# A new program order for a two-layer hybrid backbone step: segments placed by each engine's needs

**Profile.** One profiled execution on the slowest core, in us unless ns is written; L12 is line 12 of the kernel. 1 busy time (PEld: TensorE's weight loads), 2 busy tenths in 40 slices (PEclk: granted clock), 3 DMA queues, 4 the chain that ended last, 5 costly groups with the idle time before them and its releaser, 6 DMA issues.

```text
span 3670.2 us, 40266 instructions
## 1 busy us (share of the span) xinstructions
PE 2599.2 (71%) x14508; PEld 1660.2 (45%) x14508; DVE 1873.3 (51%) x4858; ACT 477.1 (13%) x1269; POOL 1682.8 (46%) x1540
## 2 busy tenths in 40 slices
PE   8888577878974657766667785787799461656277
PEld 6687455545873524343454154654479450000011
DVE  1334987414368547444576068732254778644701
ACT  2312012311100211110001001131111010000000
POOL 0000377352015535545454647853300467777764
PEclk8898778899987758777779987898999786865599
DMA  9666699798578999978899988996756899999997
GB/s 351 243 238 239 247 347 376 273 344 315 226 267 327 394 413 385 385 304 332 337 352 365 364 302 330 385 349 256 309 196 239 332 359 368 362 366 368 335 373 291
DMA packets 280417, 1187.82 MB, mean 324 GB/s; under 512 B 33000, under 2 KB 36104, under 8 KB 235164
## 3 DMA queue, kind: packets, MB, share of 16 engines
q0 software_dynamic: 221184, 805.40, 58.2%
q1 hardware_dynamic: 51576, 369.79, 25.8%
q10 hardware_dynamic: 7460, 10.06, 0.7%
HBM read 1181.15 MB, written 3.94 MB: 323 GB/s over the span
## 4 chain that ended last, share of the span: by engine, by line
PE 31%; POOL 27%; DVE 13%; DMA 13%; issue 12%; another core or an unknown queue 2%; ACT 2%; ACTq 1%; SPq 0%; DVEq 0%; POOLq 0%
POOL rows L2269 27%; PE bank L951 7%; PE bank L928 6%; DMA rows<-in_peer_u,picked 5%; DMA rows<-in_peer_v,picked 5%; PE bank L1249 4%; PE bank L954 3%; PE bank L1207 3%; DVE rows L2201 2%; PE bank L1181 2%; DMA ring<-in_blocks 2%; PE bank L875 1%; PE bank L885 1%; PE bank L917 1%
## 5 line engine op out<-in xcount | busy, mean ns | idle before, releaser
L2269 POOL DMA_INDIRECT rows<-in_peer_u,picked x768 | 915.2, 1192 | 1368.7 <-DVE picked L2201 404.7
L2201 DVE CUSTOM_DVE_ANT_0 rows<-rows,h 128x1024 f32<-128x1024 f32 x768 | 921.9, 1224 | 464.7 <-DMA rows<-in_peer_u,picked 441.6
L2269 POOL DMA_INDIRECT rows<-in_peer_v,picked x768 | 767.4, 999 | 594.4 <-PE bank L1249 315.9
L1249 PE MATMUL bank<-rows,spread 128*32 128x512 f32 x3072 | 752.7, 689 | 343.8 <-DMA rows<-in_peer_v,picked 288.5
L1249 PEld LDWEIGHTS bank<-rows,spread 128*32 128x32 f32 x3072 | 109.9, 115 | 928.4 <-DMA rows<-in_peer_v,picked 700.3
L928 PE MATMUL bank<-ring,hT 128*128 128x256 f32 x1920 | 478.8, 410 | 8.7 <-ACT hT L1345 8.6
L951 PE MATMUL bank<-hT,ring 128*128 128x128 f32 x2944 | 396.8, 291 | 101.2 <-DVE arena L1861 67.4
L951 PEld LDWEIGHTS bank<-hT,ring 128*128 128x128 f32 x2944 | 377.0, 206 | 124.1 <-issue 103.5
L928 PEld LDWEIGHTS bank<-ring,hT 128*128 128x128 f32 x1920 | 391.9, 208 | 77.7 <-ACT hT L1345 9.5
L954 PE MATMUL bank<-arena,ring 128*128 128x128 f32 x1440 | 197.9, 282 | 2.3 <-issue 2.3
L1861 DVE TENSOR_TENSOR arena<-bank,arena 128x128 f32<-128x128 f32 x192 | 55.7, 290 | 268.5 <-ACT arena L1403 262.7
(11 more groups left out here) (248 smaller groups left out, 2221.7 us busy)
## 6 DMA issues: line engine op xcount, KB each, us to landing
ring<-in_blocks SPq DMA_DIRECT2D x326, 1024.0 KB
rows<-in_blocks SPq DMA_DIRECT2D x22, 1024.0 KB, 6.7
rows<-in_peer_u,picked POOLq DMA_INDIRECT x768
rows<-in_peer_v,picked POOLq DMA_INDIRECT x768
arena<-in_keys ACTq DMA_DIRECT2D x4, 1024.0 KB, 8.0
out<-x SPq DMA_DIRECT2D x3, 512.0 KB
states<-in_states ACTq DMA_DIRECT2D x2, 520.0 KB
x<-in_x_sample SPq DMA_DIRECT2D x1, 1024.0 KB, 20.6
```

Source lines behind the costliest of these rows:

```text
L1249: last = pe.matmul(bank[EXPERT_BANKS[hf]][at:at + 32, :], spread_w[:, w0:w0 + 32], r[:, hf * 512:(hf + 1) * 512], start=c == 0, stop=c == 31)
L2201: row_used(v.tensor_tensor_reduce(out=r, in0=r, in1=h2[:, local(t), :], scale=1.0, scalar=0.0, op0=ALU.mult, op1=ALU.add, accum_out=act2[: ...
L2269: g.indirect_dma_start(row[m % ROWS], None, flat[kind], bass.IndirectOffsetOnAxis(ap=at, axis=0))\
```

**Timings so far.**

| | before |
|---|---|
| time, median of 3 | 3680.67 us (3671.41 to 3683.25) |
| the profiled execution's own time, and its span | 3671.99 us, 3670.2 us |
| TensorE matmul, weight load | 2599.2 us (71%), 1660.2 us (45%) |
| VectorE | 1873.3 us (51%) |
| ScalarE | 477.1 us (13%) |
| GpSimd | 1682.8 us (46%) |
| gathers (queue 0), weight blocks and other loads (queue 1) | 805.40 MB, 369.79 MB; 58.2%, 25.8% of the DMA engines' span |
| mean DMA rate | 324 GB/s |
| chain that ended last | PE 31%, POOL 27%, DVE 13%, DMA 13%, issue 12% |

**Reference program.**

```python
h = x * (1.0 + sc1) + sh1
(aq, ak, av, bu, bv, cq, ck, cv, co, cg, dq, dk, dv, gates) = jnp.split(h @ lp['w_in'], IN_SPLIT_POINTS, axis=-1)
...
ya = gqa_attend(...); yd = diff_attend(...); yc, c_state = mlstm_branch(...); yb = chunk_mlp(...)
y = merge_branches((ya, yb, yc, yd), gates, lp['w_branch'], lp['w_out'])
x = layer_norm(ALPHA * x + g1 * y, lp['ln_g'][0], lp['ln_b'][0])
h2 = x * (1.0 + sc2) + sh2
f = peer_ffn(h2, lp['peer_wq'], lp['peer_keys'], lp['peer_u'], lp['peer_v'])
x = layer_norm(ALPHA * x + g2 * f, lp['ln_g'][1], lp['ln_b'][1])
```

**Change tried.** The start times of the plan came from one hand-set cost for each segment, with each queue on a clock of its own. Now each segment has a time of its own and a need for each of TensorE, VectorE, ScalarE and the DMA engines. A segment ends when its own time is over and when each engine has served its need after all that was placed before. The middle step of "c" is followed at once by the next segment of its queue.

```diff
+BLOCK_DMA, ROW_DMA = 2.55, 1.27
+MERGE_NEEDS = (2.7, 0.55, 0.3, 0.75 * BLOCK_DMA)
+def needs_of(seg):
+    kind, s = seg[0], seg[1]
+    latents = s % 2
+    nt = len(tiles(s))
...
+    if kind == "p":
+        return 3.44 * nt, {2: 6.5 * nt, 4: 3.8 * nt}.get(seg[2], 0.0), 0.42 * nt, BLOCK_DMA, 3.5 * nt
...
+    if kind == "pick":
+        return 0.0, 5.7, 0.0, 0.0, 5.7
+    if kind == "u":
+        return 0.0, 1.2 * STEP, 0.0, ROW_DMA * STEP, ROW_DMA * STEP
+    if kind == "v":
+        return 0.45 * STEP, 0.0, 0.2 * STEP, ROW_DMA * STEP, ROW_DMA * STEP
...
 def plan():
...
+    clock, free, ended, order = [0.0] * 3, [0.0] * 4, {}, []
+    def place(k, start):
+        seg = queues[k].pop(0)
+        *needs, own = needs_of(seg)
+        end = start + own
+        for e, n in enumerate(needs):
+            if n:
+                free[e] = max(start, free[e]) + n
+                end = max(end, free[e])
+        clock[k] = ended[seg] = end
+        order.append((start, seg))
+        return seg, end
...
         start, k = min(ready)
-        seg, cost = queues[k].pop(0)
-        clock[k] = ended[seg] = start + cost
-        order.append((start, seg))
+        seg, end = place(k, start)
+        if seg[0] == "c" and seg[3] == 1:
+            place(k, end)
```

The costs that this replaces, for the gathers (two rows to a segment, context first, latents second), were these:

```diff
-U_TIME, V_TIME = (1.6 * STEP, 1.4 * STEP), (2.0 * STEP, 1.35 * STEP)
```

```diff
-FIRST_BLOCKS = 7
+FIRST_BLOCKS = (7, 9)
+FILL_FROM = 4
 def fill_at(s):
...
+    steps = steps[FILL_FROM * (s % 2):]
...
 def afters():
...
-            out["A", s, 0] = [("pick", s - 1, 0, last_step)]
+            out["A", s, FILL_FROM] = [("pick", s - 1, 0, last_step)]
...
-                    if i == 0 and s % 2:
+                    if i == FILL_FROM and s % 2:
                         act.wait_ge(sem("idx_ready"), n_of(l, 0) + 1)
...
                 for i in range(n_a + LAG_V):
                     yield "A", s, i
-                    if i == 0:
-                        step(v.memset(o.cv[:, :, :, CD], 1.0))
...
                 yield "prepD", s
+                step(v.memset(o.cv[:, :, :, CD], 1.0))
```

More of the change, by code:

```diff
@@ L177, in fills @@
     some = [[("proj", b, t) for b in bs for t in tiles(s)]
-            for bs in (range(FIRST_BLOCKS, len(BLOCKS) - 2), range(len(BLOCKS) - 2, len(BLOCKS)))]
+            for bs in (range(FIRST_BLOCKS[s % 2], len(BLOCKS) - 2), range(len(BLOCKS) - 2, len(BLOCKS)))]
     mods, qs = [], LATE_MODS.get(s, [])
@@ L205 @@
 LEAD = 48 // STEP
-def attention_segments(s):
[L210 to L224, removed]
+BLOCK_DMA, ROW_DMA = 2.55, 1.27
@@ new lines @@
+MERGE_NEEDS = (2.7, 0.55, 0.3, 0.75 * BLOCK_DMA)
[3 more added lines that the diff above has]
+    nt = len(tiles(s))
+    if kind == "m":
+        return 0.9, 0.1, 0.9, BLOCK_DMA, 2.8
+    if kind == "x":
+        return 0.9, 0.0, 3.0, 0.0, 1.8
+    if kind == "p":
+        return 3.44 * nt, {2: 6.5 * nt, 4: 3.8 * nt}.get(seg[2], 0.0), 0.42 * nt, BLOCK_DMA, 3.5 * nt
+    if kind == "cg":
+        return 1.1 * nt, 0.0, 0.2 * nt, 0.0, 1.1 * nt
+    if kind == "prep":
+        return 0.5 * (nt + slots(s)), (0.4, 9.7)[latents], 1.8 * nt, 0.0, (4.0, 12.0)[latents]
+    if kind in ("A", "D"):
+        some = FILL_AT[s].get((kind, seg[2]), [])
+        proj, mod = sum(f[0] == "proj" for f in some), sum(f[0] == "mod" for f in some)
+        own = {"A": ((0.5, 0.4, 0.8, 2.2), (1.4, 0.6, 1.1, 4.4)),
+               "D": ((1.0, 1.1, 1.3, 2.2), (2.3, 2.1, 1.8, 5.0))}[kind][latents]
+        pe = own[0] + 3.44 * proj + 0.9 * mod
+        return pe, own[1], own[2] + 0.42 * proj + 0.8 * mod, BLOCK_DMA * (proj / nt + mod), max(own[3], pe + 0.5)
+    if kind == "prepD":
+        return 0.5 * (nt + slots(s)), 0.3, 1.4 * (nt + latents), 0.0, (1.5, 6.0)[latents]
+    if kind == "mid":
+        return 6.0 * nt, 10.3 * nt, (7.1, 10.0)[latents], 0.0, 15.0 * nt
+    if kind == "C":
+        n = sum(job[0] == "gb" for job in attention_jobs(seg))
+        own = (0.9, 4.4, 1.4) if seg[3] == 0 else (3.0, 4.6, 1.4)
+        return (*(a + n * b for a, b in zip(own, MERGE_NEEDS)), n * MERGE_NEEDS[3], max(11.0, own[0] + 2.7 * n))
+    if kind == "N":
+        n = len(attention_jobs(seg))
+        return (*(a + n * b for a, b in zip((0.0, 5.9, 0.0, 0.0), MERGE_NEEDS)), 7.0 + 0.5 * n)
+    if kind == "Y":
+        return 0.5, 0.0, 0.6, 0.0, 1.5
+    if kind == "L":
+        return (*MERGE_NEEDS, MERGE_NEEDS[0])
+    if kind == "out":
+        return 7.7, 2.1, 0.0, 2 * BLOCK_DMA, 8.2
+    if kind == "norm":
+        return 1.8, (5.6, 1.4)[seg[3]], 0.0, 0.0, (6.0, 2.5)[seg[3]]
+    if kind == "head":
+        return 1.8, 0.0, 4.2, 0.0, 7.0
+    if kind == "q":
+        return 8.1, 0.0, 1.8, 2 * BLOCK_DMA, 8.9
+    if kind == "pick":
[4 more added lines that the diff above has]
+        return 0.45 * STEP, 0.0, 0.2 * STEP, ROW_DMA * STEP, ROW_DMA * STEP
+    if kind == "c":
+        return ((0.0, 0.0, 1.0, 0.0, 1.5), (0.1, 0.3, 0.0, 0.0, 1.0), (0.0, 0.0, 0.6, 0.0, 1.0))[seg[3]]
+    if kind == "g":
+        return ((0.2, 0.0, 0.9, 0.0, 0.0), (0.0, 0.8, 0.0, 0.0, 0.0))[seg[3]]
+    assert kind == "f"
+    return ((0.0, 0.7, 0.0, 0.0, 0.7), (2.6, 8.4, 0.0, 0.0, 9.0), (3.4, 2.8, 0.0, 0.0, 4.0))[seg[3]]
@@ new lines, in attention_segments @@
+def attention_segments(s):
+    ts = tiles(s)
+    c = [("m", s, q) for q in EARLY_MODS.get(s, [])]
+    c += [("x", s, t) for t in ts]
+    c += [("p", s, b) for b in range(FIRST_BLOCKS[s % 2])]
+    c += [("cg", s), ("prep", s)]
+    c += [("A", s, i) for i in range(len(a_units(s)) + LAG_V)] + [("prepD", s)]
+    c += [("D", s, i) for i in range(len(d_units(s)) + LAG_V)] + [("mid", s)]
+    c += [("C", s, g // 2, g % 2) for g in range(6 if s % 2 else 4)]
+    c += [("N", s, ts[0]), ("Y", s, ts[0])]
@@ L225, in attention_segments @@
     if s % 2:
-        c += [(("C", s, 3, half), 24.0) for half in range(2)]
+        c += [("C", s, 3, half) for half in range(2)]
     else:
-        c += [(("L", s, 0, i), 2.8) for i, _ in later_merges(s, 0)]
-    c += [(("out", s, hf, ts[0]), 8.0) for hf in range(2)]
+        c += [("L", s, 0, i) for i, _ in later_merges(s, 0)]
+    c += [("out", s, hf, ts[0]) for hf in range(2)]
     if s % 2 == 0:
-        c += [(("norm", s, 0, k), 4.0) for k in range(2)] + [(("head", s, 0), 6.0)]
-        c += [(("q", s, 0, i), 8.0) for i in range(4)]
-        return c
+        return c + [("norm", s, 0, k) for k in range(2)] + [("head", s, 0)] + [("q", s, 0, i) for i in range(4)]
@@ L236, in later @@
     def later(a, b):
[L237 to L241, removed]
+        return [("L", s, 2, i) for i in range(a, b)]
+    c += later(0, 2) + [("norm", s, 1, 0)] + later(2, 3) + [("norm", s, 1, 1)] + later(3, 4)
@@ L242, in attention_segments @@
+    c += [("head", s, 1)] + later(4, 8) + [("N", s, 2)]
+    c += [("q", s, 1, i) for i in range(2)] + [("Y", s, 2)] + [("q", s, 1, i) for i in range(2, 4)]
     c += later(8, len(MERGES))
[L243 to L246, removed]
+    c += [("out", s, hf, 2) for hf in range(2)]
+    return c + [("norm", s, 2, k) for k in range(2)] + [("head", s, 2)] + [("q", s, 2, i) for i in range(4)]
@@ L249, in pick_segments @@
 def pick_segments(s, t):
-    return [(("pick", s, t, k), 5.5) for k in range(PICK_STEPS)]
+    return [("pick", s, t, k) for k in range(PICK_STEPS)]
 HALF_PICK = PICK_STEPS // 2
-U_TIME, V_TIME = (1.6 * STEP, 1.4 * STEP), (2.0 * STEP, 1.35 * STEP)
 def expert_segments(s):
     c, ts = [], tiles(s)
-    u_time, v_time = U_TIME[s % 2], V_TIME[s % 2]
     for i in range(STEPS):
-        c += [(("u", s, ts[0], i), u_time)]
-        c += {STEPS // 2 + 4: [(("g", s, ts[0], 0), 0.0)], STEPS // 2 + 8: [(("g", s, ts[0], 1), 0.0)]}.get(i, [])
+        c += [("u", s, ts[0], i)]
+        c += {STEPS // 2 + 4: [("g", s, ts[0], 0)], STEPS // 2 + 8: [("g", s, ts[0], 1)]}.get(i, [])
@@ L264, in expert_segments @@
     for t in ts:
-        c += [(("c", s, t, 0), 3.0), (("c", s, t, 1), 0.0), (("c", s, t, 2), 4.0)]
+        c += [("c", s, t, i) for i in range(3)]
         if t + 1 in ts:
-            some = pick_segments(s, t + 1) + [(("g", s, t + 1, 0), 0.0)]
+            some = pick_segments(s, t + 1) + [("g", s, t + 1, 0)]
             for i in range(LEAD):
-                c += [(("v", s, t, i), v_time)]
-                c += [(seg, 0.0) for seg, _ in some[len(some) * i // LEAD:len(some) * (i + 1) // LEAD]]
+                c += [("v", s, t, i)] + some[len(some) * i // LEAD:len(some) * (i + 1) // LEAD]
@@ L271, in expert_segments @@
             for i in range(STEPS - LEAD):
-                c += [(("u", s, t + 1, i), u_time), (("v", s, t, LEAD + i), v_time)]
-                c += [(("g", s, t + 1, 1), 0.0)] if i == 4 else []
-            c += [(("f", s, t, 0), 2.0)]
+                c += [("u", s, t + 1, i), ("v", s, t, LEAD + i)]
+                c += [("g", s, t + 1, 1)] if i == 4 else []
+            c += [("f", s, t, 0)]
             for i in range(STEPS - LEAD, STEPS):
-                c += [(("u", s, t + 1, i), u_time)]
```

(33 more changed lines are left out.)

**After the run.** The kernel now needs 2.9% less time.

The changed kernel takes 3566.11 us (median of 10 runs) against 3672.92 us for the kernel before, timed beside it. The ratio is 0.9712, with a 95% interval of 0.9688 to 0.9737: faster by 107 us, where 45 us were forecast and 3550 to 3695 us given as the range. The time lies in the range, but the gain is more than twice the forecast one.

A forecast was written before the change was run, and what follows sets the result against it. The prediction took DMA engines to bound gather stretches, TensorE attention alone, and neither the hand-over. From 3680.67 us it took 35 for the early work and 10 for spread gathers: about 3636 us, range 3550 to 3695.

The forecast's parts named there:

- What bounds the kernel: Where the change acts: DMA engines limit during row gathers, TensorE during attention alone, neither at the context-to-latents hand-over.
- Nine projection blocks and four early attention units ahead of the choice, 30 to 40 us: At both layers' hand-over to the latents: TensorE work moved into the hole gains 15 to 20 us each layer.
- Gathers spread into the attention, 10 us: In the attention stretches: the new order spreads gathers there and cuts TensorE's waits, about 10 us of gain.
- Attention ahead of the gathers, to 3735 us: Latents' expert stage: attention gets ahead of gathers, stretching it some 90 us net, to about 3735 us; slower 0.20.

The follow-up runs named there:

- without the early start: The changed kernel with seven first projection blocks instead of nine and no unit ahead of the choice: 3556.25 us, 0.9666 of the time before.

**Why the prediction was wrong in its sum.**

**The main cause.** The kernel became 107 us faster (3672.92 to 3566.11 us, ratio 0.9712) because the new order spreads the context's 256 row gathers over the whole of the latents' attention. Before, they stood densely in about the first three quarters of the way to the latents' first queries, slowed the attention, and then left the gather queue empty for 384 us in two holes, until the latents' choice had half of its indices. The two constants that set this spacing, changed in the kernel before, gave 0.9663 (0.9626 to 0.9701). Undoing the spacing in the changed kernel gave 1.0059. Changed one at a time, with the rest of the order untouched, the constants gave 0.9911 for the rows of `u` and 0.9859 for those of `v`, a product of 0.9771. The rest, some 40 us, came only with both, which also moves the latents' own rows behind more of the next attention; that share was not separated.

**What bounds the kernel: right.** The prediction said that the DMA engines are the limit beside gathers, TensorE is the limit beside attention alone, and neither at the hand-over from the context's stage to the latents'. In the stretch between the context's last value sum and the latents' first gather of layer 1, TensorE was busy 175.74 of 187 us and the DMA engines 0.55 of their time. The Trainium skill, "DMA: Bandwidth & Descriptors", section "Issuing engines are not separate DMA queues", says that DMAs from all issuing engines end on the same 16 engines and interleave. The trace agrees: from 500 to 600 us of the kernel before GpSimd's rows (32.37 MB) and SyncE's weight blocks (6.29 MB) together keep them at a share of 1.00. In the two holes the same engines carried little but weight blocks, at 0.56 and 0.55.

**Nine projection blocks and four early attention units ahead of the choice, 30 to 40 us: wrong, it was nothing.** The step that failed was to read TensorE's hole at the hand-over as time that TensorE's work could fill. In the 20 us in which TensorE did nothing VectorE was busy for 17.92 us, and the prediction said that its work stays; the right reading was that VectorE ends the hole. Made alone, this part took 1.0001 (0.998 to 1.0022) of the time before: TensorE did the two blocks earlier and then waited 39.1 us for VectorE's copies of the keys, where it had waited 42.0 us. What stands ahead of those copies on VectorE is the choice and, before, 28 dot products of 1224 ns, about 34 us; the two more blocks made that 36 dot products. The Trainium skill, "PSUM — Partial Sum Buffer", section "Engine vs sequencer instructions", says that VectorE's queue is strictly first in, first out and that TensorE's matmuls start in program order. The trace agrees: VectorE made the first copy at 460 us, behind all 36 of these dot products, and the 39.1 us are one wait of one instruction, in which no matmul ran.

**Gathers spread into the attention, 10 us: the right mechanism, too small by a factor of eight to twelve.** The two spacing constants alone brought 3.37% of 3685 us, about 124 us, of which the product of the single changes accounts for 84 us. The prediction went by TensorE's list of waits (288.5 us for value rows, 161.3 us for coefficients) and set most of it aside as lying in the last stage or where gathers set the pace. For the coefficients that was right (146.4 of the 161.3 us come after 2900 us), but that list can't show this cost: in the holes TensorE was busy, at 159.46 of 174 and 175.74 of 187 us. The row that shows it is the gather queue's own wait for the latents' indices, 383.9 us in two pieces, and it was not read. For the attention, in layer 1 from the first projection to the first queries, the trace has both sides. Before, all of TensorE and then its value sums alone (busy TensorE, weight loads, other engines):

```profile
sum 648.00, PE 523.02 PEld 388.27 DVE 324.88 ACT 118.65 POOL 278.86; mean PE 261.51 PEld 194.14 DVE 162.44 ACT 59.33 POOL 139.43
...
sum 648.00, PE 84.92 PEld 16.36; mean PE 42.46 PEld 8.18
```

and after the change:

```profile
sum 537.00, PE 467.86 PEld 366.23 DVE 312.42 ACT 117.59 POOL 253.78; mean PE 233.93 PEld 183.11 DVE 156.21 ACT 58.79 POOL 126.89
...
sum 537.00, PE 55.36 PEld 9.50; mean PE 27.68 PEld 4.75
```

Of the 111 us, 56 are idle TensorE (125 to 69), 30 are value sums, of which fewer now come ahead of the queries (84.92 to 55.36), and 26 are the same other work in less time (438 to 412). The granted clock rose beside it, in the projections from 0.85 to 0.89 of full speed, a mean over the two levels of 1.2 and 2.4 GHz; how much of the 26 us is due to it was not measured.

**Attention ahead of the gathers, to 3735 us: did not come.** The prediction feared that the latents' experts of layer 0 would stretch. From their first dot product to their last sum they took 1057 us before and 1045 us after.

**What was luck.** That the time fell in the stated range and in the forecast direction owes something to two errors against each other: 35 us were counted for a part that gave nothing, and 10 us for the part that gave the gain.

**Why 384 us of empty queue were worth 107 to 124 us.** The gathers that fill the holes are the context's own, which last longer for it: the `v` rows of layer 0 ran from 617 to 880 us before and from 633 to 1001 us after. What is gained is that the attention comes to its queries earlier; after that the latents' choice, some 57 us on VectorE in the changed kernel's own costs, and the remaining `v` rows still come. The two layers differ in this. In layer 0 the latents' first `u` row followed their queries by 101 us (904 to 1005 us), since `v` rows were still being issued until 1001 us, and 28 us of the 123 were left at the end of the stage. In layer 1 it followed by 56 us (2664 to 2720 us), about the length of the choice, and another 82 us were gained. In the last stage, with no attention left, little changed: 705 us before and 697 us after from the 32nd dot product to the last sum.

**What to carry to other kernels.**

When two streams share in-order engines, look at the queue of each stream for the time in which it has nothing to issue, not only at the waits of the busiest engine: an engine that is busy in the hole shows no wait. Then give the stream that would run dry a slower place in the order, until it ends when its next work arrives; here two constants did as much as a model of every engine (0.9663 and, without the early start, 0.9666). And before a hole on one engine is counted as time to fill, ask which engine ends it: if that one is full, work put into the hole only moves it.

**What was not expected of the hardware.**

A gather of 128 rows (0.52 MB), with next to nothing else on the DMA engines, came at a steady 1.42 us: in the last stage of the changed kernel 96 rows of `v` took 136 us, from 3354 to 3490 us, at 366 GB/s. Beside the attention the dense order was slower on average (2.06 us for a row of `v` in layer 0 of the kernel before), though it kept that pace while no weight block was moving (14 rows in the 20 us from 740 us). The changed kernel is slower there still, at 2.89 us for a row, and faster as a whole.
